# The setup of a fused two-model kernel: small vectors from one host-made table and one row, input and first weight piece in halves

## The edit

The host now makes one table, `columns` (128 rows of 774 words): the four blocks of vectors already transposed, the head gains, the positions and the router weights. A second array, `gains`, holds the other small vectors end to end, and one transfer spreads it over the partitions. The transposes into `vcols`, the clearing of their source, and the copies behind them are gone. The table of constants is loaded in two parts: its first 512 columns first, on ScalarE's queue, the rest behind the second weight piece on SyncE's. x comes in two tiles on two semaphores, the first piece of `w_in` in two halves of its depth (four of eight row blocks each), and the second piece is requested once the first half has landed. Rounding, low part and product of the first piece are made by half depth, both token tiles of the first half ahead of the second half; VectorE makes the second half's low part after the split of x. TensorE runs five matmuls (`hold`) on an unused bank ahead of the norm's transposes and three behind them; their result is not read.

```diff
+HEAD_GAIN_AT = 4 * P
+POS_AT = HEAD_GAIN_AT + 4
+ROUTERS_AT = POS_AT + NT
+COLUMNS = ROUTERS_AT + 2 * KD * N_EXP
+FRONT = 4 * P
...
-        vcols = sb("vcols", [P, 4 * P])
+        columns = sb("columns", [P, COLUMNS])
+        vcols = columns[:, 0:4 * P]
+        head_gain = columns[:, HEAD_GAIN_AT:HEAD_GAIN_AT + 4]
+        pos_i = columns[:, POS_AT:POS_AT + NT].bitcast(I32)
...
+        def in_range(n, part):
 
             W = KD * (IN_COLS[n][1] - IN_COLS[n][0])
-            act.activation(in_high[n % 2][:, 0:W], piece.ap[:, 0:W], ACT.Copy).then_inc(in_rounded, 1)
-
-        def split_in(dve, n, piece):
-
-            W = KD * (IN_COLS[n][1] - IN_COLS[n][0])
-            dve.wait_ge(in_rounded, n + 1)
-            dve.tensor_tensor(slots_r[:, n % SLOTS, 0:W], piece.ap[:, 0:W], in_high[n % 2][:, 0:W].bitcast(F32),
+            return slice(0, W) if part is None else slice(part * W // 2, (part + 1) * W // 2)
+
+        def in_step(n, part):
+
+            return n + 2 if part is None else part + 1
+
+        def round_in(act, n, piece, part=None):
+
+            c = in_range(n, part)
+            act.activation(in_high[n % 2][:, c], piece.ap[:, c], ACT.Copy).then_inc(in_rounded, 1)
+
+        def split_in(dve, n, piece, part=None):
+
+            c = in_range(n, part)
+            dve.wait_ge(in_rounded, in_step(n, part))
+            dve.tensor_tensor(slots_r[:, n % SLOTS, c], piece.ap[:, c], in_high[n % 2][:, c].bitcast(F32),
                               ALU.subtract).then_inc(in_split, 1)
...
             @block.tensor
             def _(pe):
-                pe.wait_ge(ld["consts"], 16)
-                pe.wait_ge(ld["vec"], 16 * len(VECTORS))
-                b = banks.open("vec", DVE)
-                for t in range(4):
-                    ins = pe.transpose(b.ap[:, t * P:(t + 1) * P], vrows[:, t, :], ident)
-                ins.then_inc(bank_full, 1)
+                pe.wait_ge(ld["front"], 16)
+                hold(pe, 5, psum[7])
                 norm.tensor(pe)
+                hold(pe, 3, psum[7])
                 for n, (c0, c1) in enumerate(IN_COLS):
                     piece = ring["in", n]
-                    pe.wait_ge(in_split, n + 1)
                     wl = slots_r[:, n % SLOTS, 0:KD * (c1 - c0)].rearrange("p (k n) -> p k n", k=KD)
                     wh = in_high[n % 2][:, 0:KD * (c1 - c0)].rearrange("p (k n) -> p k n", k=KD)
-                    for t in range(NT):
-                        tt = slice(t * P, (t + 1) * P)
-                        b = banks.open(("proj", n, t), (DVE, ACTE)[t])
-                        if b.emptied:
-                            pe.wait_ge(*b.emptied)
-                        for k in range(KD):
-                            if n == 0 and t == 0:
-                                norm.wait_chunk(pe, k)
-                            i = matmul_split(pe, b.ap[:, 0:c1 - c0], (h_high[:, k, tt], h_low[:, k, tt]),
-                                             (wh[:, k, :], wl[:, k, :]), k == 0, k == KD - 1)
-                        i.then_inc(bank_full, 1)
+                    opened = [banks.open(("proj", n, t), (DVE, ACTE)[t]) for t in range(NT)]
+                    for part in range(2) if n == 0 else (None,):
+                        pe.wait_ge(in_split, in_step(n, part))
+                        ks = range(KD) if part is None else range(part * KD // 2, (part + 1) * KD // 2)
+                        for t, b in enumerate(opened):
+                            tt = slice(t * P, (t + 1) * P)
+                            if ks[0] == 0 and b.emptied:
+                                pe.wait_ge(*b.emptied)
+                            for k in ks:
+                                if n == 0 and t == 0:
+                                    norm.wait_chunk(pe, k)
+                                i = matmul_split(pe, b.ap[:, 0:c1 - c0], (h_high[:, k, tt], h_low[:, k, tt]),
+                                                 (wh[:, k, :], wl[:, k, :]), k == 0, k == KD - 1)
+                            if ks[-1] == KD - 1:
+                                i.then_inc(bank_full, 1)
...
             @block.vector
             def _(dve):
                 link = chain(dve, dve_step)
-                dve.memset(vrows[:, :, :], 0.0).then_inc(vrow_zeroed, 1)
-                b = banks["vec"]
-                dve.wait_ge(bank_full, b.full)
-                dve.tensor_copy(vcols[:, :], b.ap[:, :]).then_inc(emptied[b.by], 1)
                 norm.vector_scale(dve)
-                dve.wait_ge(emptied[b.by], b.done)
-                split_in(dve, 0, ring["in", 0])
+                split_in(dve, 0, ring["in", 0], 0)
+                dve.wait_ge(ld["columns"], 16)
                 for k in range(KD):
                     b = banks["n1", k // 2]
                     dve.wait_ge(h_rounded, (k | 1) + 1)
...
                     if k % 2:
                         i.then_inc(emptied[DVE], 1)
 
-                dve.wait_ge(ld["pos"], 16)
-                link(dve.tensor_copy(pos_f[:, :], pos_i[:, :]))
+                split_in(dve, 0, ring["in", 0], 1)
+                link(dve.tensor_copy(pos_f[:, :], pos_i))
+                dve.wait_ge(ld["consts"], 16)
                 for t in range(NT):

...
-                        dve.wait_ge(ld["misc"], 16 * (len(MISC) + len(HEAD_GAINS)))
+                        dve.wait_ge(ld["gains"], 16)
...
-                dve.wait_ge(ld["spread"], 64)
-                for l in range(2):
-                    c = VCOL["norm2_w_2"] + 8 * l
-                    dve.tensor_copy(vcols[:, c:c + 8], spread_g[:, l, :])
-                    c = VCOL["ada_b_2"] + 48 * l + 24
-                    dve.tensor_copy(vcols[:, c:c + 16], spread_b[:, l, :])
...
             @block.scalar
             def _(act):
-                act.dma_start(consts[:, :], A["consts"][:, 0:CONSTS["sin2d"][1]]).then_inc(ld["consts"], 16)
-                act.wait_ge(vrow_zeroed, 1)
-                for tile, row, name, n in VECTORS:
-                    src = flat(name).rearrange("(r c) -> r c", c=P)
-                    if name == "ssd_conv_w_2" and tile == 2:
-                        src = src[P:, :]
-                    act.dma_start(vrows[row:row + n, tile, :], src[0:n, :]).then_inc(ld["vec"], 16)
-                act.wait_ge(ld["x"], 16)
-                norm.scalar_squares(act)
-                act.wait_ge(ring["in", 0].sem, ring["in", 0].full)
-                round_in(act, 0, ring["in", 0])
-                act.wait_ge(emptied[DVE], banks["vec"].done)
+                act.dma_start(consts[:, 0:FRONT], A["consts"][:, 0:FRONT]).then_inc(ld["front"], 16)
+                act.dma_start(columns[:, :], A["columns"]).then_inc(ld["columns"], 16)
+                for t, src in enumerate(norm.srcs):
+                    act.wait_ge(ld[f"x{t}"], 16)
+                    act.activation(norm.xn[:, t, :], src, ACT.Square, accum_out=eps_rows[:, t:t + 1]).then_inc(squared, 1)
+                act.wait_ge(ld["in0_front"], 16)
+                round_in(act, 0, ring["in", 0], 0)
+                act.wait_ge(ld["columns"], 16)
                 for k in range(KD):
                     b = banks["n1", k // 2]
                     act.wait_ge(bank_full, b.full)
                     act.activation(h_high[:, k, :], b.ap[:, k % 2 * S:(k % 2 + 1) * S], ACT.Identity,
                                    scale=h_gain(k)).then_inc(h_rounded, 1)
+                act.wait_ge(ring["in", 0].sem, ring["in", 0].full)
+                round_in(act, 0, ring["in", 0], 1)
                 act.wait_ge(ring["in", 1].sem, ring["in", 1].full)
                 round_in(act, 1, ring["in", 1])
...
             @block.sync
             def _(sp):
-                sp.dma_start(X[:, :, :], A["x"].rearrange("b (t p) d -> p (b t) d", p=P)).then_inc(ld["x"], 16)
+                for t in range(NT):
+                    sp.dma_start(X[:, t, :], A["x"][0, t * P:(t + 1) * P, :]).then_inc(ld[f"x{t}"], 16)
+                first = view(ring["in", 0], 0, KD, 512)
+                sp.dma_start(first[:, 0:KD // 2, :], w_in[:, 0:KD // 2, 0:512]).then_inc(ld["in0_front"], 16)
+                sp.dma_start(first[:, KD // 2:KD, :], w_in[:, KD // 2:KD, 0:512]).then_inc(ring["in", 0].sem, 16)
+                issued[0] = 1
+                sp.wait_ge(ld["in0_front"], 16)
                 load_weights(sp, 2)
-                sp.dma_start(pos_i[:, :], A["positions"].rearrange("b (t p) -> p (b t)", p=P),
-                             allow_slow_non_contiguous=True).then_inc(ld["pos"], 16)
-                for name in MISC:
-                    a, b = GAIN[name]
-                    sp.dma_start(gains[:, a:b], flat(name).partition_broadcast(P)).then_inc(ld["misc"], 16)
+                sp.dma_start(consts[:, FRONT:], A["consts"][:, FRONT:CONSTS["sin2d"][1]]).then_inc(ld["consts"], 16)
                 load_weights(sp, SLOTS)
-                for l in range(2):
-                    sp.dma_start(routers[:, l].rearrange("p (h j) n -> p h (j n)", h=2),
```

(90 more changed lines are left out.)

## The program it belongs to

```python
SEQ, D_MODEL, N_IN = 256, 1024, 3688

def rms_norm(x, g):
    xf = x.astype(jnp.float32)
    y = xf * lax.rsqrt(jnp.mean(xf * xf, axis=-1, keepdims=True) + EPS)
    return (y * g.astype(jnp.float32)).astype(x.dtype)

h = rms_norm(x, attn_norm_g[l])          # x is 256 x 1024
...
proj = h @ w_in                          # w_in is 1024 x 3688
dq, dk, dv, iq, ik, iw, cq, ckv, kpe, gd, gm = jnp.split(proj, IN_OFFSETS, axis=-1)
q_a = rope(rms_norm(dq.reshape(b, s, DSA_HEADS, DSA_HEAD_DIM), dsa_q_g), pos)
...
```

## The kernel as it stood

| | before |
|---|---|
| median of 3 runs (range) | 2228.65 us (2225.99 to 2233.58) |
| profiled execution: span | 2228.2 us |
| PE busy | 2031.3 us, 91% of the span |
| DVE busy | 972.5 us, 44% |
| ACT busy | 648.4 us, 29% |
| HBM read | 620.76 MB, 279 GB/s over the span |
| granted clock, 0 to 100 us / 100 to 300 us | 1.00 / 0.94 |
| DMA share, 300 to 420 us / 1230 to 1500 us / 1780 to 2000 us | 0.80 / 1.01 / 1.01 |
| the load of x (1 MB), issue to landing | 7.1 us |
| a piece of w_in (2 MB), issue to landing, median of six | 18.4 us |

### Profiler output for the unedited kernel

One profiled execution on the slowest core, in us unless ns is written; L12 is line 12 of the kernel. 1 busy time (PEld: TensorE's weight loads), 2 busy tenths in 40 slices (PEclk: granted clock), 3 DMA queues, 4 the chain that ended last, 5 costly groups with the idle time before them and its releaser, 6 DMA issues. The chain is left out here.

```text
span 2228.2 us, 25120 instructions
## 1 busy us (share of the span) xinstructions
PE 2031.3 (91%) x10198; PEld 1076.7 (48%) x10198; DVE 972.5 (44%) x1668; ACT 648.4 (29%) x1284; POOL 72.4 (3%) x106
## 2 busy tenths in 40 slices
PE   6987987999899999999899999988899899999887
PEld 5844444444377888878643333322345422222222
DVE  4687224454688888882522221222466400001002
ACT  4243123111277667762211111100226111111100
POOL 0101010000000000000000000000120000000000
PEclk9998998999899999999999999999999999999999
DMA  8547567899433433322669999999830499999997
GB/s 291 204 147 264 189 248 291 341 397 382 125 97 95 131 115 114 110 99 76 281 265 428 427 428 427 427 427 429 332 147 1 175 428 426 427 425 427 426 426 300
DMA packets 147321, 623.57 MB, mean 280 GB/s; under 512 B 15460, under 2 KB 66151, under 8 KB 109063
## 3 DMA queue, kind: packets, MB, share of 16 engines
q1 hardware_dynamic: 142288, 601.65, 67.8%
q0 software_dynamic: 2352, 16.91, 2.0%
q10 hardware_dynamic: 2566, 3.41, 0.5%
HBM read 620.76 MB, written 1.18 MB: 279 GB/s over the span
## 5 line engine op out<-in xcount | busy, mean ns | idle before, releaser
L2907 PE MATMUL bank<-slots,xgTe 128*64 128x512 f32 (+1 forms) x1664 | 373.2, 595 | 31.9 <-DMA slots<-in_moe_w 31.8
L3128 DVE TENSOR_TENSOR actse<-sge,bank 32x512 f32<-32x512 f32 (+1 forms) x48 | 32.8, 682 | 498.0 <-PE bank L2907 278.8
L2907 PEld LDWEIGHTS bank<-slots,xgTe 128*64 128x64 f32 (+1 forms) x1664 | 107.5, 124 | 273.4 <-issue 229.0
L2907 PE MATMUL bank<-slots,aTe 128*64 128x512 f32 (+1 forms) x704 | 165.2, 612 | 13.9 <-issue 13.9
L3025 ACT ACTIVATE sge<-bank 32x512 f32<-32x512 f32 (+1 forms) x48 | 28.3, 590 | 480.3 <-PE bank L2907 480.1
L516 PE MATMUL bank<-slots_r 128*128 128x512 f32 x416 | 163.4, 393 | 0.0
L515 PE MATMUL bank<-hT_r,slots_r 128*128 128x512 f32 x384 | 155.6, 405 | 0.0
L517 PE MATMUL bank<-slots_r 128*128 128x512 f32 x384 | 152.0, 396 | 0.0
L585 PE MATMUL bank<-slots,hT 128*128 128x512 f32 (+1 forms) x320 | 133.2, 578 | 4.5 <-DVE hT L482 3.0
L2907 PEld LDWEIGHTS bank<-slots,aTe 128*64 128x64 f32 (+1 forms) x704 | 48.6, 129 | 113.9 <-issue 113.9
L3037 ACT ACTIVATE aTe<-bank 128x512 f32<-128x512 f32 x32 | 19.1, 597 | 275.2 <-PE bank L2964 275.2
(11 more groups left out here) (571 smaller groups left out, 3159.0 us busy)
## 6 DMA issues: line engine op xcount, KB each, us to landing
slots<-in_moe_w SPq DMA_DIRECT2D x148, 2048.0 KB, 26.2
slots<-in_ada_w SPq DMA_DIRECT2D x24, 2048.0 KB, 12.1
extra0e<-in_moe_w SPq DMA_DIRECT2D x23, 2048.0 KB, 26.4
slots<-in_ssd_in_w SPq DMA_DIRECT2D x48, 512.0 KB, 5.3
slots<-in_moe_w_gate SPq DMA_DIRECT2D x23, 1024.0 KB, 10.4
slots<-in_moe_w_up SPq DMA_DIRECT2D x23, 1024.0 KB, 12.4
slots<-in_moe_w_down SPq DMA_DIRECT2D x23, 1024.0 KB, 7.4
rowsB<-acum_rows POOLq DMA_DIRECT2D x16, 1024.0 KB, 5.9
```

Of the source, the lines that this page charges most:

```text
L2907: i = pe.matmul(bank[64 * n:64 * n + NJ * CAP, :], lhsT(4 * h + k), wv[:, 0, n * 512:(n + 1) * 512], start=(h == 0 and k == 0), stop=(h == ...
L3128: i = dve.tensor_tensor(acts[r_, :], sg[r_, :], psum[1][r_, :], ALU.mult)
```

## Measured

Change in run time: -0.22%.

The changed kernel took 2223.47 us (median of 7 runs, 2219.32 to 2228.59), the kernel before 2228.16 us (median of 7, 2225.99 to 2233.97). The ratio is 0.9978, 95% interval 0.9967 to 0.9988: 4.9 us faster (2.7 to 7.4), and 10.3 us were forecast. The profiled execution had a span of 2222.3 us, 5.9 us shorter than that of the trace before.

What follows compares the result with a forecast made beforehand. The prediction took the first product to wait on a chain of preparations, last VectorE's rounding, low part and split of x. From 2228.65 us it took 8 for the earlier start and 2.3 for pace: 2218.3 us, range 2211 to 2225 us.

Steps and rivals of the forecast that it cites:

- The start: First product: half-depth rounding and low part bring the first matmul to about 15 us, 8 us earlier.
- the transposes of x: Ahead of the first product: x squared by 9 us, its transposes done by 11.5 us.
- The pace: First product's early matmuls: full pace from the start would save 2.8 us; 2.3 us counted for extra matmuls and transposes.
- The second piece: Rival after the first piece: requested late, it stalls TensorE 4 us or more; within 0.3%, chance 0.20.
- The shift: Later stages: weights are requested as slots come free, so even those at the DMA's limit move forward whole.
- The table: Small transfers taken from the queues at the start: no later TensorE wait stood on them; nothing counted.
- The forecast slower case: First 300 us: more early TensorE work lowers the granted clock by 0.08, costing about 17 us: 2235 us; chance 0.03.

## Looking back

### Why the prediction was right about the start and wrong about the time

**The measured outcome and its main cause.** The change gained 4.9 us (2.7 to 7.4) because the first product starts 7.7 us earlier (15.30 for 22.98 us) and runs at full pace from its start; it stops short of the 10 us that this makes because the new table of small vectors, counted as free, costs about 3 us. With the table and the row alone, and with the input and the first piece whole and no extra matmuls, the kernel took 2232.82 us, 3.1 us slower than before (0.7 to 5.8), with its first matmul at 22.80 us. The first piece and x in parts and the extra matmuls, on top of it, brought 9.2 us by the medians, 7.1 us by the two ratios.

**The start, right but for one step.** The prediction had the first half of the piece land near 10 us, its low part end near 14 us and the first matmul come at 15 us, 8 us earlier. Measured: rounding from 10.13 us, low part until 14.4 us, first matmul at 15.30 us. The step that missed: the transposes of x, forecast to be done by 11.5 us, ended at 13.1 us, since TensorE had the extra matmuls to run first (from 5.26 us for 6.08 us). Nothing hung on it in that trace, as the low part ended later; without the extra matmuls the transposes began at 8.25 us and the product at 15.35 us. In the kernel with its arrays in the former order the same extra matmuls took 7.43 us, and its first product came at 16.38 us, 1.1 us later.

**The pace, right.** It counted 2.3 us for matmuls 0.23 us apart from the start. At the end of the first piece the lead, by which an instruction starts earlier than in the trace before, had grown from 7.7 to 10.2 us (ScalarE's copy of its second tile at 26.95 us for 37.14 us), so 2.5 us. That copy in the trace before:

```profile
37.14 0.60 ACT L598 ACTIVATE proj<-bank 128x512 f32<-128x512 f32 x1 [7.22 <-PE bank L517]
```

Without the extra matmuls they ran 0.43 us apart from 15.9 to 18.5 us, where the granted clock was 0.55 (15 to 18 us): that is 1.2 GHz, and 0.23 us comes with a granted clock of 1.00, 2.4 GHz. In the kernel before they were 0.43 us apart as well, from 23.5 to 28.7 us; the 1.00 of its rows there says nothing, as that trace's record of the clock begins at 28.9 us. The Trainium skill, "TensorE: Matmul & The Clock Gate", section "Wait — 56ns, not 53.3ns?", has starts of 512-column matmuls 426.7 ns apart at the low clock and 215.7 ns at the high one. The trace agrees at the low clock (0.43 us); at the high one it shows 231 to 233 ns, with a weight load before every matmul.

**The second piece, named and put at nothing.** The prediction named a stall of TensorE by the late second piece as a rival (4 us or more) and left it out of its sum. The piece was requested only when the first half had landed; its rounding waited for it until 19.91 us, and TensorE waited 1.20 us. That piece's copy came 12.63 us after the first one's, where 11.20 us is the rule later: 1.4 us lost, and the lead was 8.5 us at the instruction that starts at 59.8 us in the trace before. In another execution of the same program the piece was there by 18.25 us, the distance was 11.33 us and the lead 9.7 us. So the term is 0.1 to 1.4 us.

**The shift, right.** "Even those at the DMA's limit should move forward whole": two fills on VectorE, for which the first transfers were made to wait, moved the first matmul by 9.0 us in the changed kernel and by 8.6 us in the kernel before, and cost 9.3 us by the medians (7.6 us by the ratios) and 8.7 us (5.6 to 11.8). In the kernel before the trace stays 8.6 to 8.8 us behind from 59.8 us to the end: the stages at the DMA's limit give nothing back.

**The table, wrong: this step failed.** The prediction said of the small transfers that they stood on no later wait of TensorE, and counted nothing for taking them away. That they were off the path is right (the first matmul came 0.2 us earlier without them). That the change of their form is free is not: the kernel with the table alone, and the changed kernel held back until its first matmul came at 24.31 us, both stand 0.6 us ahead at 59.8 us in their traces (the kernel before itself 0.0 to 0.7 us in three) and are 3.1 us (0.7 to 5.8) and 3.6 us (1.3 to 5.8) behind by the timed ratios. Shown of it is 0.7 us: dropping and resizing buffers moved the buffer of the rounded weights, the only operand of the first product that moved, and the distance of that product's matmuls went from 231.1 to 233.3 ns, about 336 times. With all buffers at their former places the pace was 231.1 ns again.

**What stays open.** The other 2 to 3 us. The order of the arrays in the chip's memory isn't it in the kernel before: the new order there gave 1.0002 (0.9992 to 1.0012). With the former order, or with the former places, the changed kernel took 2223.19 and 2222.67 us, for 2223.47 and 2223.67 us unchanged; whether a part of the gap lies there, these intervals don't tell. Nor is it more time at the low clock over the whole execution: the mean granted clock of the twelve timed runs with the table alone was 0.979, that of the 35 runs of the kernel before beside them 0.978. No stage of the traces shows it either, since the lead moves by more than that between executions: from 213 to 630 us it changed by -0.8 and -1.1 us in two executions of the changed kernel and by -4.0 us in one with the same program on the core and the arrays in their former order. It went as far apart as +2.8 us in the kernel without the extra matmuls and -4.3 us in the one with its buffers put back. These two rows (busy time by stretch) are, first, of the kernel without the extra matmuls:

```profile
203.00:617.00 414.00, 369.02 (x1714) 184.75 (x1712) 185.78 (x402) 98.42 (x188) 14.93 (x24) 0.97 0.70 269
```

and of the one with the buffers put back:

```profile
206.00:625.00 419.00, 373.67 (x1703) 186.62 (x1702) 183.97 (x397) 96.85 (x183) 14.90 (x24) 0.95 0.69 264
```

The granted clock was 0.97 in the first and 0.95 in the second, over the same work, 414 and 419 us long. A stretch at the low clock behind the last weights cost 1.7 to 2.1 us in three of the seven traces with the table and in none of four without it. That may be a part of the gap, but seven and four traces don't decide it.

**The forecast slower case** needed the granted clock to fall by another 0.08 up to 300 us. It did not: from 100 to 300 us it was 0.94 after and 0.94 before, and the changed kernel reached 213 us with its lead whole (10.5 us).

### What to carry to other kernels

Where the first product waits for load, rounding and split of a whole piece, do it by half depth, and give TensorE unread work while it waits: here the two made 7 to 9 us of 2230 (leaving the unread work out cost 1.1 to 1.5 us, within the noise). Keep such work short enough that what TensorE must do next doesn't queue behind it. A wait that is off the path gains nothing when it is removed, and a change of buffers is not free because it does less: time it alone against the rest, with enough runs to see 0.15%. When one pair of traces has lost or won some us between distant points, look at the granted clock and at a second trace of the same program before looking for a cause.

### What the runs showed of the hardware that I had not expected

- The pace of back-to-back fp32r matmuls with 512 columns, each with its weight load, was 231.1 ns with one operand buffer at byte 195,616 of the partition and 233.3 ns with it at 193,344, in every trace of either kind. Why, no run shows.
- Two executions of one program, 2219.5 and 2222.3 us long, had the same lead to within 0.6 us from 213 to 1,560 us; a stretch at the low clock some 20 us before the end made 1.7 us of their difference.
- Two copies of the kernel before came out with a ratio of 0.9991 (0.9982 to 0.9999). A tenth of a per cent is about the limit of what such timed comparisons settle.
